# Normalising the second mixer's v on ScalarE, with factors from GpSimd, in place of VectorE

## What was changed

The normalisation of the 16 prompt tiles, (v - mean) * rstd, becomes one ScalarE activation, v * rstd + (-mean * rstd), with scale and bias taken by partition. GpSimd makes the bias in a third operation. ScalarE normalises tile n - 7 in turn n, right after the GELU of tile n - 5; GELU into a buffer now waits for ScalarE's own normalisation and for VectorE's measurement three tiles back. The sample tile stays on VectorE.

```diff
@@ -201,7 +201,7 @@
     mhalf = nxt("mhalf", [128, 2])
     vst = nxt("vst", [128, 2, 6])
     vmv = nxt("vmv", [128, 2, 2])
-    vrs = nxt("vrs", [128, 2, 2])
+    vrs = nxt("vrs", [128, 2, 4])
     lst = nxt("lst", [128, 2, 5, 12])
     lmv = nxt("lmv", [128, 2, 5, 2])
     lrs = nxt("lrs", [128, 2, 5, 2])
@@ -478,11 +478,13 @@
                 p = 16 if n == 16 else 128
                 g.wait_ge(dve_done, at("dve", "vaggr", n))
                 if n >= 2:
-                    g.wait_ge(dve_done, at("dve", "vnorm", n - 2))
+                    g.wait_ge(act_done, at("act", "vnorm", n - 2))
                 g.wait_ge(pool_done, pool.n)
                 pool(g.tensor_scalar(out=vrs[0:p, n % 2, 0:1], in0=vmv[0:p, n % 2, 1:2], scalar1=EPS, scalar2=None, op0=ALU.add).then_inc(pool_done, 1))
                 g.wait_ge(pool_done, pool.n)
                 pool(g.tensor_tensor(out=vrs[0:p, n % 2, 1:2], in0=vrs[0:p, n % 2, 0:1], in1=mhalf[0:p, 0:1], op=ALU.pow).then_inc(pool_done, 1))
+                g.wait_ge(pool_done, pool.n)
+                pool(g.tensor_scalar(out=vrs[0:p, n % 2, 2:3], in0=vmv[0:p, n % 2, 0:1], scalar1=-1.0, scalar2=vrs[0:p, n % 2, 1:2], op0=ALU.mult, op1=ALU.mult).then_inc(pool_done, 1))
                 pool.mark("vrs", n)
             g.wait_ge(pe_done, at("pe", "v", 16))
             load(Wpb, "w_pb", 0, ld_wpb)
@@ -819,25 +821,19 @@
                 aggr(vmv[0:p, n % 2, :], vst[0:p, n % 2, :])
                 dve.mark("vaggr", n)
 
-            def v_norm(n):
-                v.wait_ge(pool_done, at("pool", "vrs", n))
-                if n == 16:
-                    x = vg[n % 3][0:16, :]
-                    ts(x, x, vmv[0:16, 0, 0:1], vrs[0:16, 0, 1:2], ALU.subtract, ALU.mult)
-                    cp(vhs, x)
-                    dve.mark("vnorm", n)
-                    v.wait_ge(ld_v, 16)
-                    tt(x, x, bc_sgb[:, 0, :], ALU.mult)
-                    tt(x, x, bc_sgb[:, 1, :], ALU.add)
-                    dve.mark("vsout")
-                else:
-                    ts(vb[:, :, n * 128:n * 128 + 128], vg[n % 3].rearrange("p (h d) -> p h d", h=4), vmv[:, n % 2, 0:1],
-                       vrs[:, n % 2, 1:2], ALU.subtract, ALU.mult)
-                    dve.mark("vnorm", n)
+            def v_sample():
+
+                x = vg[1][0:16, :]
+                v.wait_ge(pool_done, at("pool", "vrs", 16))
+                ts(x, x, vmv[0:16, 0, 0:1], vrs[0:16, 0, 1:2], ALU.subtract, ALU.mult)
+                cp(vhs, x)
+                dve.mark("vhs")
+                v.wait_ge(ld_v, 16)
+                tt(x, x, bc_sgb[:, 0, :], ALU.mult)
+                tt(x, x, bc_sgb[:, 1, :], ALU.add)
+                dve.mark("vsout")
             for n in range(17):
                 v_stats(n)
-                if n:
-                    v_norm(n - 1)
                 tick(s5, 3)
 
             def mix(h, half):
@@ -862,7 +858,7 @@
                 dve.mark("mixs", h)
 
             tick(s5, 100)
-            v_norm(16)
+            v_sample()
             mix(0, 0)
             mix(0, 1)
             skip(0)
@@ -1195,9 +1191,16 @@
                 x = vg[n % 3][0:p, :]
                 s.wait_ge(pe_done, at("pe", "v", n))
                 if n >= 3:
-                    s.wait_ge(dve_done, at("dve", "vnorm", n - 3))
+                    s.wait_ge(act_done, at("act", "vnorm", n - 3))
+                    s.wait_ge(dve_done, at("dve", "vaggr", n - 3))
                 func(x, PS[2 + n % 2][0:p, :], AF.Gelu_apprx_tanh)
                 act.mark("v", n)
+
+            def v_norm(n):
+                s.wait_ge(pool_done, at("pool", "vrs", n))
+                func(vb[:, :, n * 128:n * 128 + 128], vg[n % 3].rearrange("p (h d) -> p h d", h=4), AF.Identity, bias=vrs[:, n % 2, 2:3],
+                     scale=vrs[:, n % 2, 1:2])
+                act.mark("vnorm", n)
 
             def u_out(q):
                 s.wait_ge(pe_done, at("pe", "u", q))
@@ -1224,6 +1227,8 @@
                     u_out(n)
                 if n >= 5:
                     v_out(n - 5)
+                if n >= 7:
+                    v_norm(n - 7)
                 for q in TURN_AT.get(n, []):
                     lt_out(q)
                 if n in (3, 4):
@@ -1232,6 +1237,7 @@
                     widen_B(2, (n - 12,))
                 if n in (19, 20):
                     widen_B(3, (n - 19,))
+            v_norm(15)
             s.wait_ge(ld_h0, 16)
             copy(h0b.rearrange("p a b c -> p (a b c)"), h0.rearrange("p a b c -> p (a b c)"))
             act.mark("h0b")
@@ -1497,7 +1503,7 @@
             def mix(h, half):
 
                 if h == 0:
-                    t.wait_ge(dve_done, at("dve", "vnorm", 15))
+                    t.wait_ge(act_done, at("act", "vnorm", 15))
                     t.wait_ge(act_done, at("act", "v", 16))
                     t.wait_ge(act_done, at("act", "us"))
                 elif h == 2:
@@ -1511,7 +1517,7 @@
             def mix_sample(h):
                 if h % 2 == 0:
                     t.wait_ge(act_done, at("act", "LTo", 12 if h == 0 else 15))
-                    t.wait_ge(dve_done, at("dve", "vnorm", 16))
+                    t.wait_ge(dve_done, at("dve", "vhs"))
                 i = mm(PS[4][:, h * 16:h * 16 + 16], vhs[:, h * 128:h * 128 + 128], ws00b[:, h, :], True, True)
                 done(i, "sgus", h)
             mix(0, 0)
```

## The computation

```python
def layer_norm(x, g, b):
    mu = jnp.mean(x, axis=-1, keepdims=True)
    xc = x - mu
    var = jnp.mean(xc * xc, axis=-1, keepdims=True)
    return xc * lax.rsqrt(var + LN_EPS) * g + b

def spatial_mix(v, w_s, b_s):              # chunks of 128 positions, 4 heads of 128
    s = jnp.einsum('hts,bnshd->bnthd', w_s * mask, vp)
    return s + b_s...

z = x @ w_in + b_in
u_a, z_b, gate_a, gate_b = jnp.split(z, [...])
y_a, hT_re, hT_im = s5_mixer(u_a, ...)      # diagonal complex scan, the first mixer
u_b, v_b = jnp.split(jax.nn.gelu(z_b), 2, axis=-1)
v_b = layer_norm(v_b, sgu_ln_g, sgu_ln_b)   # 512 wide; also an output for the sample rows
y_b = u_b * spatial_mix(v_b, sgu_w, sgu_b)
merged = sigmoid(gate_a) * (y_a @ w_branch_a) + sigmoid(gate_b) * (y_b @ w_branch_b)
mix = merged @ w_out + b_out
x1 = layer_norm(ALPHA * x + mix, ln1_g, ln1_b)
# ... feed-forward, embedding branch, second layer norm
```

## The kernel as it stood

| | us |
|---|---|
| median of 3 runs | 1195.73 (1195.36 to 1318.53) |
| the profiled execution, its own time | 1190.2 |
| its span, slowest core (others 1171.1 to 1186.6) | 1188.7 |
| TensorE busy | 978.6 (82%) |
| VectorE busy | 733.4 (62%) |
| ScalarE busy | 289.4 (24%) |
| GpSimd busy | 122.0 (10%) |

### Its profile

One profiled execution on the slowest core, in us unless ns is written; L12 is line 12 of the kernel. 1 busy time (PEld: TensorE's weight loads), 2 busy tenths in 40 slices (PEclk: granted clock), 3 DMA queues, 4 the chain that ended last, 5 costly groups with the idle time before them and its releaser, 6 DMA issues.

```text
span 1188.7 us, 17918 instructions; the slowest of 8 cores (1171.1 to 1188.7 us)
## 1 busy us (share of the span) xinstructions
PE 978.6 (82%) x5746; PEld 490.2 (41%) x5746; DVE 733.4 (62%) x1143; ACT 289.4 (24%) x440; POOL 122.0 (10%) x168
## 2 busy tenths in 40 slices
PE   1589927368799936983999999999998999999991
PEld 0245513234445512461444444344443445674440
DVE  7888887646264415672468458784586864861348
ACT  0344433233342200230330023200232002440010
POOL 9003230000003000000001001010010100100003
PEclk9889957779899968996999999999999999999996
DMA  9970029740357995029442346723466233553211
GB/s 160 162 89 2 1 29 134 105 71 9 74 89 113 130 128 108 1 52 249 142 142 72 107 118 209 213 80 111 123 211 196 72 107 94 164 175 110 78 56 73
DMA packets 97520, 129.64 MB, mean 109 GB/s; under 512 B 6995, under 2 KB 87763, under 8 KB 96918
## 3 DMA queue, kind: packets, MB, share of 16 engines
q1 hardware_dynamic: 79894, 91.71, 25.0%
q0 software_dynamic: 17536, 36.78, 23.7%
HBM read 154.38 MB, written 25.54 MB: 151 GB/s over the span
## 4 chain that ended last, share of the span: by engine, by line
PE 55%; DVE 21%; DMA 10%; issue 5%; SPq 3%; another core or an unknown queue 3%; ACT 1%; DVEq 1%; POOL 0%; ACTq 0%; POOLq 0%
PE psa L1350 33%; PE psb L1350 21%; DVE strm L543 4%; DMA ring<-sc_w_up 4%; DVE hid L543 3%; DMA yT<-yS 3%; DMA strm<-x_tok 3%; SPq L358 2%; DVE k L543 1%; DVE lst L569 1%; DVE dd L549 1%; DVE strm L549 1%; DVE strm L553 1%; DVE dd L553 1%
## 5 line engine op out<-in xcount | busy, mean ns | idle before, releaser
L1350 PE MATMUL psa<-x1T,ring 128*128 128x512 bf16 (+1 forms) x1280 | 236.5, 343 | 29.2 <-DMA ring<-sc_w_up 22.4
L1350 PE MATMUL psb<-ring,hid 128*128 128x512 bf16 x1024 | 229.4, 379 | 0.0
L1350 PEld LDWEIGHTS psa<-x1T,ring 128*128 128x128 bf16 x1280 | 122.1, 98 | 143.1 <-issue 52.0
L543 DVE TENSOR_TENSOR hid<-rl 128x512 bf16<-128x512 f32 (+1 forms) x160 | 94.2, 589 | 90.7 <-ACT rl L1133 59.4
L1350 PEld LDWEIGHTS psb<-ring,hid 128*128 128x128 bf16 x1024 | 99.1, 98 | 118.7 <-issue 1.7
L1133 ACT ACTIVATE rl<-psa,cst 128x512 f32<-128x512 f32 (+1 forms) x160 | 96.7, 604 | 172.9 <-PE psa L1350 113.3
L1133 ACT ACTIVATE sig<-psa,bhalf 128x512 f32<-128x512 f32 (+1 forms) x100 | 60.2, 604 | 174.6 <-PE psa L1350 162.1
L1133 ACT ACTIVATE pgt<-pgt 128x512 f32<-128x512 f32 (+1 forms) x34 | 21.4, 629 | 310.2 <-DVE pgt L543 310.2
L543 DVE TENSOR_TENSOR pgt<-psa,bpg 128x512 f32<-128x512 f32 (+1 forms) x34 | 23.5, 691 | 89.7 <-PE psa L1350 88.9
L1350 PE MATMUL psa<-xJ,Wub 128*128 128x512 bf16 (+1 forms) x160 | 37.4, 392 | 40.6 <-DMA xJ<-xT 34.9
L1350 PE MATMUL psa<-xJ,Wgb 128*128 128x512 bf16 (+1 forms) x320 | 66.6, 354 | 4.7 <-DVE vb L543 4.7
(11 more groups left out here) (197 smaller groups left out, 1167.0 us busy)
## 6 DMA issues: line engine op xcount, KB each, us to landing
ring<-sc_w_up SPq DMA_DIRECT2D x128, 256.0 KB, 4.2
ring<-sc_w_down SPq DMA_DIRECT2D x128, 256.0 KB, 3.7
sc_w_up<-w_up POOLq DMA_DIRECT2D x8, 1024.0 KB, 48.0
sc_w_down<-w_down POOLq DMA_DIRECT2D x16, 512.0 KB, 60.6
strm<-x_tok SPq DMA_DIRECT2D x16, 512.0 KB, 11.2
o_y<-strm SPq DMA_DIRECT2D x16, 512.0 KB, 3.4
xJ<-xT POOLq DMA_DIRECT2D x3, 1024.0 KB, 28.8
Wgb<-w_in POOLq DMA_DIRECT2D x2, 1024.0 KB, 15.1
```

The source lines that it names most:

```text
L543: dve(v.tensor_tensor(out=out, in0=a, in1=b, op=op).then_inc(dve_done, 1))
L1350: return t.matmul(out, lhsT=lhsT, rhs=rhs, start=start, stop=stop, **kw)
```

## Forecast, written ahead of the run

TensorE was taken to pace the changed stretch until about 132 us, then VectorE. Terms 2.7 + 3.9 - 0.5 = 6.1 us at the first mixing, taken as 5.5 us overall: 1190.0 us, range 1184.0 to 1196.0.

## On the chip

New time over old: 0.9955, so close to no change.

The changed kernel takes 1188.33 us (median of 10 runs, 1184.9 to 1212.97), the kernel before 1195.55 us (median of 10 runs, 1190.38 to 1318.53). The ratio is 0.9955, with a 95% interval of 0.9934 to 0.9976: 5.4 us faster (1195.55 x 0.0045), between 2.9 and 7.9 us. The profiled execution took 1184.99 us, against 1190.2 us.

The account below looks back on a forecast made before the run.

Parts of the forecast that it names:

- Up to tile 10 only VectorE's delay behind TensorE's supply can be gained, at most 2.7 us: Up to tile 10: ready at 132.6 us, measured at 135.3 us, so VectorE catching up gains at most 2.7 us.
- Until about 132 us TensorE sets the pace: Stretch from about 88 us: TensorE paces until about 132 us, then VectorE's chain of waits does, to about 169 us.
- From tile 10 on, six normalisations leave the chain, 3.9 us: After tile 10's measurement: normalisations of tiles 9 to 14 leave VectorE's chain, worth 3.9 us.
- At the sample tile 0.5 us is lost again: Sample tile: removing the last normalisation gains nothing, as VectorE waits for GpSimd's third operation, costing about 0.5 us.
- The sum: At the first mixing: 2.7 + 3.9 - 0.5 = 6.1 us earlier.
- It lasts: Behind the first mixing: weight loads, casts and yT's landing move forward too; 5.5 us taken for the whole kernel.
- a loss of 0.6 us behind it: Behind the first mixing: 6.1 us earlier there, but only 5.5 us taken for the whole kernel.
- ScalarE absorbs its part: ScalarE, idle 21 us ahead of those GELUs, was expected to absorb 16 added instructions priced at 594 ns each.
- The strongest rival, ScalarE blocking TensorE while it waits for factors: Ahead of GELUs and evictions: 0.5 us more in some ten paced turns, about 1200 us; no separate chance given.

## Review

### Why the prediction was right, and which terms of it were off

**The main cause.** The kernel became 5.4 us faster (ratio 0.9955, 0.9934 to 0.9976) because 16 normalisations of 546 ns left VectorE, whose chain paces the stretch from 132 to 169 us, and on cores with an early supply of v all of it from 88 us. This was tested: with an equal instruction per tile put back on VectorE alone, ScalarE and GpSimd still doing the new work, the kernel took 1.0012 (0.9982 to 1.0041) of the time of before, and the first spatial mixing came at 172.5 us in place of 165.8 (173.6 before; 172.6 to 172.7 on the cores of before whose v began as early). With the cost doubled in the kernel before, the mixing came 9.5 us later and the kernel took 1.0099 of its time.

**"Up to tile 10 only VectorE's delay behind TensorE's supply can be gained, at most 2.7 us": right.** Before, VectorE measured tile 10 (its bn_stats) 2.73 us after its GELU was done, on all eight cores within 0.06 us; after the change 0.17 us (0.16 to 0.19): 2.56 us gained. The median core shows 3.5 us, but 1.0 us of it is the start of the supply, which was that much earlier in the profiled execution. With only tiles 0 to 8 moved the delay was also 0.17 us, and VectorE of core 0 waited six times, 4.5 us, for v where it had waited once, 0.6 us. So nine normalisations, 5.9 us of work, were worth 2.6 us at the median core: the rest turned into waits for the supply. "Until about 132 us TensorE sets the pace" was true of the later cores only. On three of the eight VectorE never waited for v ahead of tile 10, and its own chain from 88.7 us did not reach tile 10 before 134.8 us on any core, so that before the change an early supply was of no use. After it, a core whose v began at 82.3 us measured tile 10 at 129.1 us and began the first mixing at 162.65, 10.0 us ahead of the earliest core before (172.62): there nearly all of the 10.4 us of removed work was gained.

**"From tile 10 on, six normalisations leave the chain, 3.9 us": right.** The stretch from measuring tile 10 to measuring the sample tile went from 31.7 to 28.0 us on the median core. With only tiles 9 to 15 moved it went to 27.6 us, and the first mixing came 4.1 us earlier, 4.6 us at equal starts of v.

**"At the sample tile 0.5 us is lost again": the net was wrong in sign, by 1 us; the loss itself was 0.2 us.** The prediction let the last normalisation's removal count for nothing, as VectorE then waits for the factors, and charged GpSimd's third operation. That operation did cost 0.43 us with its gap (0.25 us, on 16 rows), and VectorE's wait grew from 0.96 to 1.80 us. But with no normalisation beside it on VectorE, GpSimd's first operation took 0.21 us in place of 0.45, so the start of the sample tile's normalisation behind its measurement went from 2.56 to 2.76 us only; with the extra VectorE instruction put back it was 3.0 us, and GpSimd's first operation took 0.45 us again. And two operations that the prediction left unchanged became shorter, 0.87 to 0.53 us and 0.83 to 0.52 us, 0.65 us together. Net, on the median core, the stretch from the measurement to the first mixing went from 6.04 to 5.59 us. The two shorter operations go with GpSimd's third operation for this tile and not with the moved instructions: they took 0.88 and 0.83 us in the kernel with only tiles 0 to 8 moved, in which the sample tile has no third operation, and 0.53 and 0.52 us in all three that have it.

**The sum.** 2.56 + 3.78 + 0.45 = 6.8 us at the first mixing, where the prediction had 6.1; with the earlier start of v it was 7.8 us in the profiled execution. The weight loads and casts, which GpSimd issues after the last factors, began 6.9 us earlier on core 0, the landing of yT ended 6.1 us (core 4) and 8.5 us (core 0) earlier, and the first merge of the branches came 8.0 us earlier: all moved forward, as predicted. By stages, with tiles 9 to 15 moved alone 4.6 us were gained and with tiles 0 to 8 alone 2.8 us, 7.4 together; the 0.6 us missing to 6.8 are waits that only one of the two orders has, such as 0.46 us of VectorE behind ScalarE's copy ahead of tile 15's measurement after the whole change.

**"It lasts": not contradicted, but not settled to the microsecond.** The whole kernel gained 5.4 us where 5.5 was taken, but with an interval of 2.9 to 7.9 us, a sum that was 0.7 us short and a loss of 0.6 us behind it that came from no row, so close a hit is luck. The median core began the feed-forward's input only 5.0 us earlier (the first output of its up-projection came 5.5 us earlier), so a loss of a part of the shift in the stretch of weight transfers would be one reading. One execution does not show it: with only a part of the tiles moved the same milestone came about 2.3 us later than before, though the first mixing came about 4 us earlier. The timed kernels give no such rule either. Against the kernel before, the shift of the first mixing at equal starts of v (the sum of the stages, for starts from 86.3 us on; the first and third row are larger where v begins earlier) and the change of the whole time were:

| kernel | first mixing, us | time, us (ratio x 1195.6) |
|---|---|---|
| all tiles on ScalarE | -6.8 | -5.4 (-7.9 to -2.9) |
| tiles 9 to 15 on ScalarE | -4.6 | -4.2 (-7.3 to -1.1) |
| tiles 0 to 8 on ScalarE | -2.8 | -2.3 (-5.4 to +0.7) |
| all on ScalarE, VectorE's cost put back | -0.2 to 0.0 | +1.4 (-2.2 to +4.9) |
| VectorE's cost doubled | +9.1 to +10.1 | +11.8 (+6.8 to +17.0) |

The shift lies inside each interval, and a straight line fitted to the five rises by about 1.1 us for one. A shift passed on whole fits all; the missing 1.4 us of the changed kernel are within its uncertainty, and whether some of it is lost to transfers stays open.

**"ScalarE absorbs its part": right, at a higher price than forecast.** The activation took 806 ns, not the 594 ns of the GELU of the same shape, 12.9 us of ScalarE time in all. The price was read off an instruction without operands by partition: ScalarE's identity of the same shape with a bias by partition took 684 ns, and this one has a bias and a scale. The Trainium skill, ScalarE: Activation LUTs, section "What ACT_TABLE_LOAD costs", gives 186 ns + 0.833 ns an element and about 93 ns for each such operand, and an estimate by it is 799 ns; the trace agrees within 7 ns. GpSimd's third operation took 687 ns on average, not 450. Both higher prices cost nothing that shows, by the kernel with VectorE's cost put back. The strongest rival, ScalarE blocking TensorE while it waits for factors, stayed small: 4.2 us of such waits in all, of which 3.12 us stood before the last tile, when the GELUs were done.

### What to carry to other kernels

Moving work off the pacing engine is worth its duration plus the gap to the next instruction (here 0.65 us for a 546 ns one) only while that engine is the last to arrive; where it trails a supplier, count only its delay, since beyond it the gain turns into waits (5.9 us of work were worth 2.6 at the median core here). Read this from how long a tile lies ready before it is taken up, and on more than one core: where cores start at different times, one can be held by the supplier and another by the engine itself. An instruction of the same size put back on the one engine separates its time from everything else that a change of order does.

### What the runs showed of the hardware that was not expected

How long GpSimd's operations on 128x1 operands take goes with what VectorE runs beside them. The timeline of GpSimd in the kernel after, core 0, for tile 15 and the sample tile:

```profile
155.90 1.20 POOL L483 TENSOR_SCALAR vrs<-vmv 128x1 f32<-128x1 f32 x1 [1.58 <-ACT vb L1129]
157.24 1.40 POOL L485 TENSOR_TENSOR vrs<-vrs,mhalf 128x1 f32<-128x1 f32 x1
158.82 0.93 POOL L487 TENSOR_SCALAR vrs<-vmv,vrs 128x1 f32<-128x1 f32 x1 [0.18 <-POOL vrs L485]
160.96 0.21 POOL L483 TENSOR_SCALAR vrs<-vmv 16x1 f32<-16x1 f32 x1 [1.21 <-DVE vmv L575]
161.32 0.56 POOL L485 TENSOR_TENSOR vrs<-vrs,mhalf 16x1 f32<-16x1 f32 x1
162.05 0.25 POOL L487 TENSOR_SCALAR vrs<-vmv,vrs 16x1 f32<-16x1 f32 x1 [0.18 <-POOL vrs L485]
```

The first three ran from 155.90 to 159.75 us, while VectorE worked through 128x1088 operations with two tensors from SBUF (1.28 and 1.29 us each, 155.72 to 159.62); the last three, on 16 rows, while it stood idle: 3.5 us of operations against 1.0. That it is not the number of rows is seen at tile 0 on core 4: there operations on 128 rows took 0.38, 0.57 and 0.26 us, beside VectorE operations with at most one tensor from SBUF. The Trainium skill, SBUF — State Buffer, section "SBUF: two separate sides", states that the two engines share one pair of SBUF ports, locked for a whole instruction, and that a VectorE operation with two SBUF inputs holds it against a GpSimd operation that reads SBUF. The trace agrees: the first three ended 0.09, 0.43 and 0.13 us behind the end of a VectorE operation with two such inputs. It does not cover all that is seen. The sample tile's first operation took 0.45 us beside a VectorE operation with one tensor input and 0.21 us beside an idle VectorE; no run here shows why.

VectorE's operations on 16x512 f32 took 0.87 and 0.83 us where GpSimd's first weight load had been issued 0.2 us ahead of the first of them (169.41 and 169.62 us, core 0 before), and 0.53 and 0.52 us where it was issued 0.07 us behind (162.55 and 162.48 us, core 0 after). It is the same on all cores of all six kernels: 0.87 or 0.88 and 0.83 us where the load was 0.2 us ahead, 0.53 or 0.54 and 0.51 or 0.52 us where it was behind. No run here separated the order of the two from other causes.
